# A two-layer hybrid backbone on one core: four high-part buffers, decay strips made later, modulation slots freed singly, activation tables named

**Profile.** One profiled execution on the slowest core, in us unless ns is written; L12 is line 12 of the kernel. 1 busy time (PEld: TensorE's weight loads), 2 busy tenths in 40 slices (PEclk: granted clock), 3 DMA queues, 4 the chain that ended last, 5 costly groups with the idle time before them and its releaser, 6 DMA issues. The chain is left out here.

```text
span 2687.0 us, 55983 instructions
## 1 busy us (share of the span) xinstructions
PE 2337.4 (87%) x23978; PEld 1953.4 (73%) x23978; DVE 1339.3 (50%) x1931; ACT 1052.1 (39%) x1441; POOL 417.2 (16%) x395
## 2 busy tenths in 40 slices
PE   3688889898889899998999986798888988798998
PEld 1565767686867768876888865676876877787997
DVE  1534545546336543445444454465565545456665
ACT  2434333323245432234223345443244255445544
POOL 0001313122124310001000010131231235200000
PEclk6798999999999989998999988898998989898999
DMA  5331313131221122232222232200000021254553
GB/s 225 135 118 65 119 41 141 40 115 56 97 71 55 63 90 94 98 126 71 94 94 95 97 113 92 77 28 25 3 26 26 3 71 63 72 161 169 175 175 122
DMA packets 64471, 242.10 MB, mean 90 GB/s; under 512 B 7136, under 2 KB 8288, under 8 KB 62688
## 3 DMA queue, kind: packets, MB, share of 16 engines
q1 hardware_dynamic: 62064, 218.66, 23.9%
q10 hardware_dynamic: 2160, 19.85, 1.9%
HBM read 232.19 MB, written 6.29 MB: 89 GB/s over the span
## 5 line engine op out<-in xcount | busy, mean ns | idle before, releaser
L394 PE MATMUL psum<-normed_high,weights_high 128*128 128x512 f32 (+1 forms) x1592 | 592.7, 372 | 102.2 <-DVE weight_ring_parts L972 58.3
L395 PE MATMUL psum<-normed_low_part,weights_high 128*128 128x512 f32 (+1 forms) x1592 | 574.2, 361 | 0.0
L396 PE MATMUL psum<-normed_high,weight_ring_parts 128*128 128x512 f32 (+1 forms) x1592 | 572.8, 360 | 0.0
L972 DVE TENSOR_TENSOR weight_ring_parts<-weight_ring,weights_high 128x1024 fp32r<-128x1024 f32 (+1 forms) x327 | 418.0, 1278 | 237.3 <-ACT weights_high L1464 230.1
L394 PEld LDWEIGHTS psum<-normed_high,weights_high 128*128 128x128 f32 x1592 | 317.6, 200 | 183.8 <-DVE weight_ring_parts L972 71.9
L1464 ACT ACTIVATE weights_high<-weight_ring 128x1024 fp32r<-128x1024 f32 (+1 forms) x327 | 340.0, 1040 | 243.7 <-PE psum L396 158.2
L396 PEld LDWEIGHTS psum<-normed_high,weight_ring_parts 128*128 128x128 f32 x1592 | 316.5, 199 | 42.4
L395 PEld LDWEIGHTS psum<-normed_low_part,weights_high 128*128 128x128 f32 x1592 | 317.9, 200 | 39.4 <-issue 1.0
L449 PE MATMUL psum<-work 64*64 64x64 f32 (+1 forms) x9088 | 310.0, 223 | 27.0 <-issue 14.4
L449 PEld LDWEIGHTS psum<-work 64*64 64x64 f32 x9088 | 295.4, 135 | 39.3 <-issue 27.9
L1262 DVE TENSOR_TENSOR work<-work,psum 128x512 f32<-128x512 f32 x144 | 99.1, 688 | 155.5 <-PE psum L449 155.4
(11 more groups left out here) (231 smaller groups left out, 3578.3 us busy)
## 6 DMA issues: line engine op xcount, KB each, us to landing
weight_ring<-in_weights SPq DMA_DIRECT2D x407, 512.0 KB, 3.3
x_scratch<-work ACTq DMA_DIRECT2D x2, 2048.0 KB, 9.2
weight_ring<-in_weights SPq DMA_DIRECT2D x16, 256.0 KB, 2.7
work<-x_scratch ACTq DMA_DIRECT2D x2, 2048.0 KB, 8.2
work<-in_ret_constants ACTq DMA_DIRECT2D x2, 1152.0 KB, 13.7
work<-in_small_weights ACTq DMA_DIRECT2D x2, 1152.0 KB, 5.1
work<-in_x ACTq DMA_DIRECT2D x1, 2048.0 KB, 14.2
constants<-in_constants ACTq DMA_DIRECT2D x1, 1315.0 KB, 8.5
```

The source lines that it names most:

```text
L394: mm(ps, w[0][:, cols], x[0], start=first, stop=False)
L395: mm(ps, w[0][:, cols], x[1], start=False, stop=False)
L396: return mm(ps, w[1][:, cols], x[0], start=False, stop=last)
L972: tt(ring_r[:, i % RING, o], ring[:, i % RING, o], high[:, n % HIGHS, o].bitcast(F32), ALU.subtract).then_inc(vec_split.sem, vec_split.ste ...
```

**Starting point.**

- time, median of 3 runs: 2694.13 us (2691.98 to 2695.18)
- profiled execution: 2688.82 us, span 2687.0 us
- mean granted TensorE clock: 0.937
- busy: TensorE, weight loads, VectorE, ScalarE, GpSimd: 2337.4, 1953.4, 1339.3, 1052.1, 417.2 us

**Task.**

```python
for l in range(2):
    mod = silu(c) @ ada_w[l] + ada_b[l]          # 6 x 1024, for latents and for context
    h = rms_norm(x, norm1_w[l]) * (1 + sc1) + sh1
    p_rw, p_ret, p_hg, p_gate = split(h @ w_in[l])
    y_rw  = rwkv7(p_rw)      # 8 heads of 64, generalized delta rule, both directions
    y_ret = retention(p_ret) # 4 heads of 128: rope, decay strips exp(-lag * rate), rms, silu gate
    y_hg  = hgrn2(p_hg)      # 4 heads of 128, gated recurrence, rms, silu gate
    merged = sum(sigmoid(gate_b) * (y_b @ w_branch[l, b]) for b in range(3))
    x = x + g1 * (merged @ w_out[l])
    x = x + g2 * (square(relu(norm2(x) @ mlp_w1[l])) @ mlp_w2[l])
return rms_norm(x_latent, final_norm_w)
```

**Change tried.**

`HIGHS` becomes 4, and the modulation's condition columns move from a buffer of their own into the working memory. VectorE ropes the first head and makes low parts of coming weights ahead of the strips, which it now makes just before the first scores. A modulation slot is counted as used when its own two matmuls are done. The block of modulation that stood in merging goes into RWKV, and one more into retention. `preload_act_table_set` names ScalarE's tables, right after the last use of the table before. HGRN's first casts no longer wait for the last RWKV gate. The diff, cut to its core:

```diff
-HIGHS = 3
+HIGHS = 4
+COND = RW_W + 1536
-        cond = sb("condition_columns", [P, KT * 32])
+        cond = work[:, COND:COND + 32 * KT]
+        def ahead(l):
+            return HIGHS if l == 0 else HIGHS + 1
...
@@ TensorE, modulation @@
-                        s = [slot("ada", *what, q) for q in range(4)]
-                        for k in range(KT):
...
-                        last.then_inc(mid_filled.sem, mid_filled.step(("ada", *what)))
+                        for q in range(4):
+                            s = slot("ada", *what, q)
+                            for k in (2 * q, 2 * q + 1):
...
+                            last.then_inc(mid_filled.sem, mid_filled.step(("ada", *what, q)))
+                        mid_filled.also(("ada", *what))
...
@@ TensorE, merging; the same on VectorE and ScalarE @@
-                    if f == 0:
-                        modulation("out", l)
...
@@ VectorE, retention @@
-                for h in range(4):
-                    S = RT_STRIP + 768 * h
-                    eng.wait_ge(act_ret.sem, act_ret.at("strip exps", l, h))
...
                     if what == "R":
...
-                            weights_low(split_at["ret", l, c, i] + HIGHS + 1)
+                            weights_low(split_at["ret", l, c, i] + ahead(l))
+                    if (what, c) == ("A", 0):
+                        for h in range(4):
+                            S = RT_STRIP + 768 * h
+                            eng.wait_ge(act_ret.sem, act_ret.at("strip exps", l, h))
...
@@ ScalarE @@
+            tables = nc.scalar.preload_act_table_set
+            LOG_EXP, SIGMOID, SILU = "natural_log_exp_and_others", "sigmoid_and_others", "silu_and_others"
...
-                            weights_high(split_at["ret", l, c, i] + HIGHS + 1)
+                            weights_high(split_at["ret", l, c, i] + ahead(l))
...
                         act(wk(Y[YR] + 512 * c)[:, lo:N], dense.get("rg", l, c)[:, 0:w], ACT.Silu)...
+                        tables(LOG_EXP)
-                        weights_high(split_at["ret", l, c, 2] + HIGHS + 1)
+                        weights_high(split_at["ret", l, c, 2] + (HIGHS - 1 if l == 0 else HIGHS + 1))
...
+                tables(SIGMOID)
...
                     low_rank(1)
+                    tables(LOG_EXP)
...
                     rsqrt(act_rwkv, wk(RW_SCR + 1024)[:, lo:N], big.get("var", l, c)[:, 0:w], 1.0 / 64, "ln", ...)
+                    tables(SIGMOID)
-                eng.wait_ge(vec_rwkv.sem, vec_rwkv.at("drained", "gate", l, 3))
+                eng.wait_ge(vec_rwkv.sem, vec_rwkv.at("drained", "O", l, 3, 1))
...
+                            if dd == 1:
+                                tables(SILU)
...
+                            tables(SIGMOID if h < 3 else LOG_EXP)
...
+                tables(SIGMOID)
...
                         if i == 3 * KT - 1:
+                            tables(LOG_EXP)
...
@@ the ring's release @@
-    return {"ada": lambda: ("ada", l, i[0]), ...
+    return {"ada": lambda: ("ada", l, *i), ...
```

More of the change, by code:

```diff
@@ L108 @@
     ("start", 0): [(0, 0), (0, 1), (0, 2), (0, 3), None],
[5 rows of a table removed]
-    ("out", 0): [(1, 11), None],
[5 rows of a table added]
 }
@@ L156, in schedule_slots @@
                     ada(name, l, key[2])
-            if key == ("ga", l, 0, 2):
-                ada("out", l)
     return out
@@ L483, in modulation @@
                             eng.wait_ge(*free)
-                        s = [slot("ada", *what, q) for q in range(4)]
-                        for k in range(KT):
-                            g = 32 * (k % 4)
-                            last = mm(ps[g:g + 32, :], cond[:, 32 * k:32 * k + 32], s[k // 2][:, BW * (k % 2):BW * (k % 2) + BW],
-                                      start=(k < 4), stop=(k >= 4))
-                        last.then_inc(mid_filled.sem, mid_filled.step(("ada", *what)))
+                        for q in range(4):
+                            s = slot("ada", *what, q)
+                            for k in (2 * q, 2 * q + 1):
+                                g = 32 * (k % 4)
+                                last = mm(ps[g:g + 32, :], cond[:, 32 * k:32 * k + 32], s[:, BW * (k % 2):BW * (k % 2) + BW],
+                                          start=(k < 4), stop=(k >= 4))
+                            last.then_inc(mid_filled.sem, mid_filled.step(("ada", *what, q)))
+                        mid_filled.also(("ada", *what))
                     for before in finished:
@@ L976, in _ @@
             split_low = [0]
-            nc.vector.memset(cond[:, :], 0.0).then_inc(vec_cond.sem, vec_cond.step(("columns clear",)))
+            nc.vector.memset(cond, 0.0).then_inc(vec_cond.sem, vec_cond.step(("columns clear",)))
             eng.wait_ge(vec_cond.sem, vec_cond.n)
@@ L1069, in _ @@
                     if what == "R":
+                        if c == 0:
+                            eng.wait_ge(loaded_ret_constants.sem, loaded_ret_constants.at("ret constants", l))
                         for i, n in enumerate(("rq", "rk")):
@@ L1079, in _ @@
                             eng.wait_ge(vec_ret.sem, vec_ret.n)
-                            weights_low(split_at["ret", l, c, i] + HIGHS + 1)
+                            weights_low(split_at["ret", l, c, i] + ahead(l))
[3 more added lines that the diff above has]
+                            eng.wait_ge(act_ret.sem, act_ret.at("strip exps", l, h))
+                            tt(wk(S, 384), wk(S, 384), wk(RT_LAG + 768, 384), ALU.mult).then_inc(vec_ret.sem, vec_ret.step())
+                            eng.wait_ge(vec_ret.sem, vec_ret.n)
+                            tt(wk(RT_A + 768 * h, 384), wk(RT_A + 768 * h, 384), wk(RT_LAG + 1152, 384), ALU.mult).then_inc(vec_ret.sem, vec_ret.step())
+                            eng.wait_ge(vec_ret.sem, vec_ret.n)
+                            tt(wk(S, 768), wk(S, 768), wk(RT_A + 768 * h, 768), ALU.add).then_inc(vec_ret.sem, vec_ret.step())
+                            eng.wait_ge(vec_ret.sem, vec_ret.n)
+                            ts(wk(S, 768), wk(S, 768), float(P) ** -0.5, None, ALU.mult).then_inc(vec_ret.sem, vec_ret.step(("strip", l, h)))
+                            eng.wait_ge(vec_ret.sem, vec_ret.n)
                     if what == "A":
@@ L1143, in _ @@
                     mix(12 + j, wk(RW_SMALL + 512 * j), ("mixed", l, 12 + j))
-                    weights_low(split_at["small", l, j] + HIGHS + 1)
+                    weights_low(min(split_at["small", l, j] + HIGHS, split_at["rw", l, 0, 2]) + 1)
                 if l > 0:
-                    weights_low(split_at["small", l, 3] + HIGHS + 1)
+                    weights_low(min(split_at["small", l, 3] + HIGHS, split_at["rw", l, 0, 2]) + 1)
                 for c in range(NT):
@@ L1594, in _ @@
                 eng.wait_ge(vec_ret.sem, vec_ret.at("ret y", l, 3))
-                eng.dma_start(wk(RW_W, 2304), wsm[l]).then_inc(loaded_small_weights.sem, loaded_small_weights.step(("small weights", l), 16))
+                n = 1536 if l == 0 else 2304
+                eng.dma_start(wk(RW_W, n), wsm[l][:, 0:n]).then_inc(loaded_small_weights.sem, loaded_small_weights.step(("small weights", l), 16))
                 def raw(i, dst, ps, key):
@@ L1618, in _ @@
                     raw(12 + j, wk(RW_SMALL + 512 * j), big.get("small", l, j), ("drained", "small", l, j))
-                    weights_high(split_at["small", l, j] + HIGHS + 1)
+                    weights_high(min(split_at["small", l, j] + HIGHS, split_at["rw", l, 0, 2]) + 1)
                 if l > 0:
@@ L1623, in _ @@
                     eng.wait_ge(act_rwkv.sem, act_rwkv.n)
-                    weights_high(split_at["small", l, 3] + HIGHS + 1)
+                    weights_high(min(split_at["small", l, 3] + HIGHS, split_at["rw", l, 0, 2]) + 1)
                 eng.wait_ge(vec_rwkv.sem, vec_rwkv.at("mixed", l, 12))
@@ L1756, in _ @@
                             b = 1 << j
+                            if h == 0 and j == 0:
+                                eng.wait_ge(vec_rwkv.sem, vec_rwkv.at("drained", "gate", l, 3))
                             if l == 0 and h == 0 and j == 0:
@@ L1995, in last_use @@
     kind, l, *i = key
-    return {"ada": lambda: ("ada", l, i[0]), "ret": lambda: (("rq", "rk", "rg")[i[1]], l, i[0]), "rv": lambda: ("rv", l, *i),
+    return {"ada": lambda: ("ada", l, *i), "ret": lambda: (("rq", "rk", "rg")[i[1]], l, i[0]), "rv": lambda: ("rv", l, *i),
             "small": lambda: ("small", l, *i), "rw": lambda: ("rkv", l, *i), "hi": lambda: ("hi", l, *i),
```

**Outcome.** Faster: a run takes 5.1% less time than it did.

The changed kernel takes 2557.53 us, against 2693.06 us for the kernel before on the same chip: 135.5 us less, a ratio of 0.9491 (95% interval 0.9473 to 0.951). The forecast was 2604 us with a range that began at 2565 us, so the direction held and the gain came out half as large again as the 90 us forecast.

A forecast was written before the change was run, and what follows sets the result against it. TensorE is busy 2337 of 2687 us, so gains come only from about 350 us of idle time and the clock. 44 + 12 + 24 + 4 + 6 = 90 us, 2694 - 90 = 2604 us, range 2565 to 2650.

The forecast's parts named there:

- the decay strips: Retention in both layers: strips made just ahead of the first scores end most of TensorE's waits, 44 of 54.3 us.
- the tables: 37 reciprocal roots: one table set, loaded ahead of the wait, takes 2.5 us off each such chain; 40 us forecast.
- the start: Wait of 28.5 us for modulation weights: slots freed singly let loads start earlier, the transfer stays; 6 us.
- the fourth high part: Fourth buffer for weights' high parts: gives room for the other gains and little of its own; no us counted.
- the five norms: Norms: shorter root chains ahead of the normed tiles that TensorE waits for; 12 us.
- the end of retention: End of retention: gain from the tables, 4 us in all.
- RWKV's term: Eight RWKV chunks: key waits, 15.0 us in all, nearly go; variance and sigmoids give about one us more each; 24 us.
- The strips' mechanism: Retention: roping and low parts come before the strips, so TensorE's longest waits, 20.6 and 18.1 us, mostly go.
- The wait for the first roped tile: Retention: TensorE's 15.6 us in two waits, counted with the strips, shrinks as roping comes first.
- The clock: TensorE: what the clock gives back named as a source of gain beside idle time, with no size.
- The rival by which the time would end slower: Strips waited for ahead of scores, named loads delay some 8 weight casts by 1.3 us; 2704 us, chance slower 0.04.

**Why the gain was larger than forecast.**

The forecast was 90 us: 44 for the decay strips, 40 for the tables, 6 for the start, and nothing of its own for the fourth high part. Measured were 135.5 us. The main cause of the outcome is the tables: with them alone the kernel before took 62.4 us less, and with them taken out the changed kernel took 61.9 us more. By runs the 135 us are: tables 62 where 40 were forecast; strips and fourth buffer together 49 where 44 were (111.0 us with these two and the tables all undone, less 62, so a difference and not a run of its own); and all the rest 24 where 6 were.

- **The step that failed first was the size of the tables' term.** It counted the five norms (12 us), RWKV (24 us, by the wait for its normalised keys and about one us more in each chunk) and the end of retention (4 us). With the named loads taken out of the changed kernel, the profile shows a loss of 9.6 us in the stages of the norms, 33.5 us in RWKV, 11.0 us in retention and 11.8 us in HGRN and merging, 65.9 us in the sum of its stages. HGRN and merging were left out of the forecast, though the table loads were there to be counted: four reciprocal roots in each layer, and a sigmoid and a SiLU for each head. With the tables as the only change they gave 11.5 us there too.
- **RWKV's term was wrong in its mechanism.** The wait for the keys was to go; it is 15.9 us after, against 15.0 us before. The chain of work that ended last in the kernel before shows why. These are pieces of it at the start of the second layer's second chunk (start us, us, what):

```profile
1843.09 1.28 ACT L1448
...
1854.36 1.21 ACT L1639
...
1860.98 1.28 ACT L1659
...
1871.99 0.70 DVE work L1185
...
1873.43 1.13 DVE work L1196
1874.62 1.56 PE psum L458 x32
```

TensorE's first product with the keys (L458) waits for VectorE, which works from 1865.4 us on without a gap over 0.1 us. The keys' root is ready at 1869.76 us, and VectorE takes it up (L1185) only at 1871.99 us, so a faster root could not shorten this wait. The loads in the chain are others: ahead of the variance's root (L1448), of the sigmoids (L1639) and of the decays' exponentials (L1659). After the change the first two no longer stand there. Nor did the gain come as idle time alone. In the second layer TensorE's idle time in RWKV hardly moved (49.7 to 48.2 us), but its granted clock rose from 0.93 to 0.98, and the same work was busy for 347.7 instead of 359.6 us; with the tables alone it was 0.98 too. In the first layer the idle time fell by 13.1 us (483.7 - 424.8 = 58.9 us to 467.4 - 421.6 = 45.8 us), but with the tables alone only to 55.2 us. What else it takes there stays open.
- **"The fourth high part gives room for the above and little of its own" was wrong.** With three buffers the changed kernel took 29.6 us more. Part of this is the second layer's first retention head (12.9 us), where the strips' term had already counted it. The rest lies mostly in that layer's HGRN and merging (14.6 us), where tiles are half as wide: in merging nine waits for low parts, 11.5 us before, are down to none, and with three buffers nine are there again, 9.7 us.
- **The strips' mechanism was right, and its size too large.** The two long waits, 20.6 and 18.1 us, are gone, and come back when the strips are put back. That cost 29.3 us and not 44; with what the fourth buffer gives elsewhere the two come to the 49 us above. The wait for the first roped tile, of which most was to go, fell only from 15.6 to 12.7 us, and the waits for the scores multiplied by the strips rose from 5.4 to 9.7 us (5.7 us with the strips put back). The stretch from the first value matmul to the first head's output became 15.2 and 19.3 us shorter in the two layers, 34.5 us. In the second layer it needs both parts: with the strips put back it loses 17.9 us, with three buffers 12.9 us.
- **The start was undersized by a little.** With modulation slots given back by the block the changed kernel took 9.0 us more, against 6 forecast. Times of one kernel spread by more than this difference, but the start alone became 11.8 us longer. The wait for modulation weights fell from 28.5 to 7.2 us, with 5.0 us of a new one, for ScalarE's condition columns, behind it.
- **One term was not in the sum.** With tables, strips and fourth buffer all undone, the rest of the change is still worth 24 us (2692.65 to 2668.52 us), of which the start makes 13.1 us by its stage. Most of the other part lies in the first layer's HGRN and merging, 9.4 us, where a block of modulation was taken out, against 2.8 us more in retention, which has one more. That it is this block was not tried by itself.
- **The clock was named and given no term.** TensorE's busy time fell by 24.4 us for the same 23,978 matmuls, as the granted clock rose from 0.937 to 0.956. This is a part of the gains above and does not add to them.
- The rival by which the time would end slower, with the strips waited for ahead of the scores and named loads delaying casts of weights, came true only in its first half and for few us (the 5.4 to 9.7 us above). TensorE's waits for low parts, which follow the casts, fell from 64.1 to 12.4 us, and ScalarE's busy time fell by 68.7 us.

The Trainium skill, in "ScalarE: Activation LUTs", section "Table sets: the hidden batching unit", says that Ln and Exp share a set, natural_log_exp_and_others, so that one after the other needs one load and not two. The trace agrees: once that set was named, 74 loads at the roots (two each, 37 times) became none, and all table loads together went from 118 to 64.

**What to carry to other kernels.**

Before a wait is counted as a gain, see in the chain whether the instruction that gets faster is the one that ends it: here VectorE came to the root 2.2 us after it was ready. Count the table loads of every stage, not only of those where the waits name ScalarE: two functions that alternate can be put in one set, and a load placed right after the last use of the table before is out of the chain that the next producer starts. Size what an extra buffer is worth in the stage with the narrowest tiles, here 128x256, where each weight lasts for the least time. And give the clock a term of its own: shorter chains can leave TensorE's idle time as it was and still let it run faster.

**What the runs showed of the hardware.**

A table load took 1.283 us in every group, and the instruction after it began 0.01 to 0.02 us behind it. The loads that went explain ScalarE's own saving: 54 x 1.283 = 69.3 us, measured 68.7 us. The Trainium skill, "ScalarE: Activation LUTs", section "What ACT_TABLE_LOAD costs", puts a switch at about 1283 ns for the load and 1380 ns for a drain; the first figure agrees, the second is not to be seen here between the load, the activation before it and the one behind it, and the measurement decides.

TensorE's granted clock moved between its two levels, 1.2 and 2.4 GHz (0.50 and 1.00 in the rows below). A mean of 0.937 over 2687.0 us is (1 - 0.937) x 2 x 2687.0 = 339 us at the lower level; 0.956 over 2554.5 us is 225 us. In the second layer's RWKV the mean rose from 0.93 to 0.98 at nearly the same idle time (49.7 and 48.2 us); by the same sum this is 57 us at the lower level before and 16 us after. Most of the difference lies where one chunk ends and the next begins. These are stretches in a row around the first such place, in the kernel before and then in the changed one (columns: length, busy us (instructions) of TensorE, its weight loads, VectorE, ScalarE and GpSimd, granted clock, DMA share, GB/s):

```profile
1842.30:1849.20 6.90, 5.76 (x14) 4.07 (x14) 2.37 (x5) 3.46 (x4) 0.60 (x1) 0.51 0.01 4
1849.20:1856.00 6.80, 5.63 (x19) 3.09 (x18) 1.82 (x4) 3.08 (x5) 1.71 (x3) 1.00 0.22 77
1856.00:1862.80 6.80, 6.40 (x16) 3.86 (x17) 5.61 (x9) 4.21 (x6) 1.95 (x1) 0.50 0.00 0
1862.80:1870.00 7.20, 6.51 (x34) 5.02 (x33) 4.80 (x6) 6.74 (x10) 3.69 (x3) 1.00 0.21 73
```

```profile
1746.00:1752.80 6.80, 5.83 (x17) 4.10 (x18) 3.20 (x8) 2.17 (x3) 1.20 (x2) 0.75 0.01 1
1752.80:1759.60 6.80, 6.19 (x23) 3.56 (x21) 1.71 (x4) 2.39 (x5) 1.74 (x3) 1.00 0.24 77
1759.60:1766.40 6.80, 5.43 (x29) 3.47 (x28) 6.52 (x9) 6.02 (x10) 1.95 (x1) 1.00 0.17 45
1766.40:1775.60 9.20, 6.74 (x26) 4.72 (x26) 8.82 (x12) 3.24 (x6) 4.96 (x4) 1.00 0.24 82
1775.60:1779.00 3.40, 3.08 (x42) 3.10 (x44) 2.19 (x4) 0.00 (x0) 3.17 (x4) 0.50 0.00 0
```

Before, two of the stretches run at the lower level, 13.7 us, though TensorE is busy for 12.2 us of them. After, half of the first does and the last one, 6.8 us together. In the first three, 20.5 and 20.4 us, there are 49 matmuls before and 69 after. Ahead of the second fall before, at 1856 us, TensorE had waited 0.69 and 0.88 us, the longer one for a sigmoid with a table load ahead of it; after, that wait and that fall are gone. Ahead of the last fall after, TensorE had waited 2.17 us for the keys. With the tables as the only change the mean of this stage was 0.98 too, and with the tables taken out of the changed kernel 0.95, so the named tables give most of the rise; which of the waits decides the level was not tried.
